# A hybrid decoder trunk on eight cores: the model behind the first layer's instruction order gets new durations and starts, and the order is searched anew

## The chip, the cores and the metric

The kernel runs as one program on the 8 cores of one Trainium2 chip. Each core computes the 128 output tokens that are its own, from the tokens up to and including them; the cores do not talk to each other. The time of a run is the device time of its slowest core in microseconds, and a kernel's time is the median over its runs. A core has a matrix engine (TensorE, PE in the rows), VectorE (DVE), ScalarE (ACT), GpSimd (POOL) and SyncE (SP), each with an instruction list of its own that it goes through in order; they meet through semaphores. DMA transfers are issued from the lists of SyncE (SPq) and ScalarE (ACTq).

## The reference

Two layers over 1024 tokens of width 1024, float32. Layer 0 is a gated DeltaNet with 8 heads of 128, cut:

```python
qkv, z, beta_logit, a_logit = split(x @ w_in)
qkv = silu(causal_conv(qkv, conv_w))              # 4 taps
q, k = l2norm(q) * DK ** -0.5, l2norm(k)          # chunks of 64 tokens in the reference
decay = exp(where(causal, gc_i - gc_j, -inf))     # gc: running sum of the gate
lmat = where(strict, (k * beta) @ k.T * decay, 0)
u, w = triangular_solve(lmat, [v * beta, k * beta * exp(gc)])
for each chunk:                                   # the scan
    v_new = u - w @ state
    o = q_dec @ state + qk @ v_new
    state = state * exp(g_last) + k_dec.T @ v_new
x = layernorm(ALPHA * x + (rmsnorm(o) * silu(z)) @ w_out)
```

Layer 1 is sliding-window attention with a window of 128, 16 query heads on 2 key heads, rotary embedding and learned sinks, a SiLU gate and an output projection, and again the residual with a layernorm.

## The kernel before

Each core projects its tokens' past (1024 tokens in two halves of 512) for the first layer, tile by tile: a tile is one head's keys, values or queries (128 columns of the weights, `k0` to `v7`), and `TILE_ORDER` is the order of the 24 tiles. A key or value tile gives two groups of matmuls, one per half; a query tile gives one, of 260 columns, since only the last 256 tokens need queries. A group is 24 matmuls (`project`, L821): 8 slices of the width times three passes, because float32 is split into a high and a low part and three of the products are kept. The weights of a tile are a slice: it is fetched into `w_raw`, its high part is copied by ScalarE (`high_half`, L550), its low part by VectorE (`low_half`, L559). Projected groups are evacuated by ScalarE (`evacuate`, L1224 and L1228), go through four convolution taps on VectorE (`piece`, L1446 and L1463) with a tanh on ScalarE (`gate_tanh`, L1235) ahead of the fourth.

Once its keys are there, a head goes through a chain: its keys are transposed on TensorE (`turn_keys`, L875), scaled on VectorE (`decayed_keys`, L1514), squared on ScalarE (`key_sums`, L1262), multiplied with themselves on TensorE (`key_products`, L883) and turned into matrices on VectorE (`matrices`, L1541). SyncE gathers and loads the diagonal blocks (L643, L652), GpSimd inverts them in 15 steps (L775, L778), SyncE scatters and gathers the result (L658, L666), VectorE transposes it (L1587), and TensorE, ScalarE and VectorE join the blocks in two joins and four levels (`join_halves`, L911 and L914; `level`, L934 to L949). The values go to memory and back for a transposition (`values_out`, L531; `values_in`, L536, four transfers on ScalarE's queue), and GpSimd scales them (L755) after the inversion of the same head. Then the head's scan runs over 8 chunks (L960, L974, L988 on TensorE; L1616, L1627 on VectorE; L1331 on ScalarE); even and odd heads have a scan buffer each, so two scans can overlap. The gate projection (L836) and the output projection (`out_head`, L1012) end the layer.

What order each engine's list has is not written by hand. `steps_of_first_layer` gives every step an engine, a queue, a cost in us and the steps that it needs; `plan` runs through them as a list scheduler: of the heads of all queues it takes the step that can begin first, by the engine's free time, the end of what it needs, a `LATENCY` and, for transfers, a `LANDING`; on a tie the earlier queue in the engine's list wins. The result (`PE_PLAN`, `ACT_PLAN`, `DVE_PLAN`, `SP_PLAN`) is fixed in the program; on the chip only the semaphores decide when a step starts, but never which is next. GpSimd's list is fixed by a loop: per head the root, the inversion with the next head's mask in it, and the scaling. The first steps, those of slices 0 and 1 and of the first two groups, are written out by hand ahead of the planned lists, among them the gate scalars (L804 on TensorE, L1473 to L1507 on VectorE), for which the input arrives in eight pieces (L1197 high part on ScalarE, L1423 low part on VectorE). The second layer is written out by hand throughout.

Of the kernel before, what the change touches and what calls it, by code (L numbers as in the profile page):

```python
# [58 lines left out]
    "k0 k1 q0 v0 v1 q1 v2 k2 k3 q2 v3 k4 "  # L59
    "q3 q4 v4 k5 v5 k6 v6 k7 v7 q5 q6 q7").split()]  # L60
# [57 lines left out]
START, LATENCY = 23.0, (0.1, 0.31)  # L118
LANDING = {"fetch": 4.5, "decays": 4.8, "vout": 4.0, "vin": 4.0, "gather": 3.9, "load": 3.0, "scatter": 2.3, "inverse": 3.2, "place": 2.8, "L": 0.35, "B": 0.35}


def steps_of_first_layer():

    def silu(kind, h):
# [3 lines left out]
              (("pe", "scan0 prep level scan1 halo query mm turn out"), ("act", "level gate fetch sq0 tail scan0 values decays sq1 scan1 tanh high end prep query"),  # L128
               ("dve", "scan0 prep turn scan1 piece level gate low tail query"), ("pool", "all"), ("sp", "out into"))
# [22 lines left out]
    for a in range(2):  # L152
        for i in range(8):
            add("pe", "mm", ("Z", a, i), 1.38, ("dve", "low", Z_AT + 4 * a + i // 2, 1),
                a and ("dve", "zt", 0, 1), not a and i == 0 and ("act", "end", NG - 1, 1))
    for h in range(GH):
        for t in (1, 0):
            add("pe", ("halo", "out")[t], ("out", h, t), 1.38, ("dve", "OG", TURN_OF[h], 1), ("dve", "low", OUT_AT[0] + h, 1),
                ("dve", "zt", 1, 1), ("dve", "KK", GH - 1, 1), t == 0 and ("pe", "out", h, 1))
    for n in range(OUT_AT[0] + GH + 2):  # L160
# [11 lines left out]
        for i in range(2):  # L172
            add("act", "high", ("high", n, i), 0.57 if n else 0.0, *((n >= 2 * RAW and ("act", "fetch", n, 0), free) if i == 0 else ()))
        for i in range(2):
            add("dve", "low", ("low", n, i), 0.66 if n > 1 else 0.0, ("act", "high", n, i))

    for h in range(GH):
# [14 lines left out]
        add("pe", "query", ("Q", h, 0), 0.7, silu("q", h), k1, h and ("dve", "Q", h - 1, 0))  # L192
# [3 lines left out]
        if h == 0:  # L196
            add("sp", "into", ("decays", 0, 0), 0.5, ("dve", "piece", 1, CONV_K - 1))
# [18 lines left out]
        add("pe", "level", ("B", h, 0), 0.55, ("dve", "T", h, 0), h and ("dve", "L", h - 1, 3))  # L216
        add("act", "level", ("B", h, 0), 0.35, ("pe", "B", h, 0))
        add("pe", "level", ("B", h, 1), 0.55, ("act", "B", h, 0))
# [6 lines left out]
        for c in range(NT):  # L225
            late = c >= W0
            if c:
                add("pe", scan, ("S", h, 3 * c), 0.22, ("dve", "ST", h, c - 1),
                    c == NT - 1 and ("dve", "OA", h, W0))
                add("dve", scan, ("RE", h, c), 0.35, ("pe", "S", h, 3 * c), ("pool", "scale", h, 0))  # L230
            add("pe", scan, ("S", h, 3 * c + 1), 0.22, *((("dve", "RE", h, c),) if c else
                (("dve", "L", h, 3), ("pool", "scale", h, 0), other >= 0 and ("dve", "OA", other, NT - 1))))
            add("act", scan, ("VN", h, c), 0.37, ("pe", "S", h, 3 * c + 1))
            add("pe", scan, ("S", h, 3 * c + 2), 0.22 * (1 + 2 * late - (c == NT - 1)), ("act", "VN", h, c),
# [1621 lines left out]
```

## Time and profile before

| what | us |
|---|---|
| median of 3 timed runs | 508.18 |
| the three runs | 508.18, 504.40, 515.31 |
| profiled execution | 503.26 |
| its span on core 2, the slowest | 501.2 |
| spans of all cores | 490.1 to 501.2 |
| PE busy | 463.9 (93%), 4289 matmuls |
| VectorE, ScalarE, GpSimd busy | 369.6, 259.5, 178.3 |
| chain that ended last | PE 65%, VectorE 13%, DMA 11% |

The span is the time from the first to the last instruction of a core; the profiled execution's own time lies 2.06 us above it. All rows are of core 2 unless they name another. A busy PE is not PE at its peak: a matmul's end is modelled, and consecutive matmuls overlap, so the work of one is read from the distance of starts or from the chain, not from its duration. PEclk is the granted clock as a share of 2.4 GHz. "Idle before" in a row is the time for which the engine did nothing just before that instruction, with what released it.

The first layer fills the span up to some 415 us: the projection of the tiles ends at 323, the output projection runs from 388 to 415, and the second layer follows.

### The profile page before, as it was taken

The numbers are of one execution on the slowest core, as the hardware profiler recorded it, in microseconds if no ns is written. First come the engines' busy times: TensorE is split into PE (matmuls) and PEld (weight loads), VectorE is DVE, ScalarE is ACT, GpSimd is POOL, SyncE is SP. The second block draws the span as 40 slices with busy tenths as digits, with TensorE's granted clock in tenths as the row PEclk, the third lists the DMA queues.
The fourth block names the chain that finished last, engine by engine and source line by source line (L and its number), as shares of the span: only waits on it lengthen the run. The fifth ranks groups of instructions, "written<-read, shape, count | busy, mean of one in ns | idle before, by whom it ended". The sixth has DMA issues, their size and how long they took to land.

```text
span 501.2 us, 11317 instructions; the slowest of 8 cores (490.1 to 501.2 us)
## 1 busy us (share of the span) xinstructions
PE 463.9 (93%) x4289; PEld 386.9 (77%) x4289; DVE 369.6 (74%) x769; ACT 259.5 (52%) x708; POOL 178.3 (36%) x324
## 2 busy tenths in 40 slices
PE   7897999799999799999999999989797999699993
PEld 6576888578888598788888879868685877598882
DVE  3756888768787688987788878975748559926874
ACT  4655756336655366554555457553434443657740
POOL 4001147581152480481263284450300002395710
PEclk9999999989999999999999999959898999999997
DMA  8624536913336525725334335457343945675411
GB/s 210 235 84 129 126 97 159 223 50 75 77 100 162 109 54 138 166 57 149 80 88 133 104 104 119 134 142 179 96 127 122 297 125 186 186 233 166 126 54 42
DMA packets 58918, 65.72 MB, mean 131 GB/s; under 512 B 37680, under 2 KB 44528, under 8 KB 58864
## 3 DMA queue, kind: packets, MB, share of 16 engines
q1 hardware_dynamic: 45024, 31.37, 24.9%
q10 hardware_dynamic: 13840, 33.63, 23.3%
q8 instruction: 34, 0.56, 0.5%
q14 instruction: 20, 0.16, 0.1%
HBM read 56.95 MB, written 6.98 MB: 128 GB/s over the span
## 4 chain that ended last, share of the span: by engine, by line
PE 65%; DVE 13%; DMA 11%; ACT 3%; issue 3%; POOL 3%; SPq 1%; ACTq 1%; DVEq 0%; POOLq 0%
PE ps L821 28%; PE ps L1012 4%; DVE w_lo L559 3%; PE ps L836 3%; PE ps L974 3%; PE ps L960 2%; PE ps L883 2%; PE ps L988 2%; PE ps L1063 2%; DMA v_turn<-v_tok 2%; PE ps L1178 2%; DMA v_tok<-in_xt 2%; DMA w_raw<-in_w_tiles 2%; POOL inverse L778 1%; DMA w_raw<-in_wa 1%
## 5 line engine op out<-in xcount | busy, mean ns | idle before, releaser
L821 PE MATMUL ps<-act_hi,w_hi 128*128 128x512 f32 (+1 forms) x320 | 123.1, 385 | 0.3 <-DVE w_lo L559 0.3
L821 PE MATMUL ps<-act_lo,w_hi 128*128 128x512 f32 (+1 forms) x320 | 123.1, 385 | 0.0
L821 PE MATMUL ps<-act_hi,w_lo 128*128 128x512 f32 (+1 forms) x320 | 123.1, 385 | 0.0
L1446 DVE SCALAR_TENSOR_TENSOR conv<-xs,convw,conv 128x512 f32<-128x512 f32 (+1 forms) x120 | 89.7, 748 | 11.0 <-ACT xs L1228 9.3
L550 ACT ACTIVATE w_hi<-w_raw 128x512 fp32r<-128x512 f32 x132 | 76.1, 622 | 34.9 <-PE ps L821 12.1
L559 DVE TENSOR_TENSOR w_lo<-w_raw,w_hi 128x512 fp32r<-128x512 f32 x102 | 69.0, 702 | 12.0 <-ACT w_hi L550 11.8
L775 POOL TENSOR_TENSOR rank<-inverse,blocks 128x24 f32<-128x24 f32 (+10 forms) x120 | 42.9, 357 | 79.1 <-DMA blocks<-blocks_in 65.7
L821 PEld LDWEIGHTS ps<-act_hi,w_hi 128*128 128x128 f32 x320 | 60.7, 190 | 8.7 <-DVE w_lo L559 1.0
L821 PEld LDWEIGHTS ps<-act_hi,w_lo 128*128 128x128 f32 x320 | 60.6, 189 | 8.1
L821 PEld LDWEIGHTS ps<-act_lo,w_hi 128*128 128x128 f32 x320 | 60.6, 189 | 8.0
L778 POOL TENSOR_TENSOR inverse<-inverse,rank 128x24 f32<-128x24 f32 (+10 forms) x120 | 47.3, 395 | 9.4
L559 POOL TENSOR_TENSOR w_lo<-w_raw,w_hi 128x512 fp32r<-128x512 f32 x30 | 38.8, 1330 | 31.8 <-ACT w_hi L550 31.8
L1331 ACT ACTIVATE v_new<-ps,sc_ssk 128x128 f32<-128x128 f32 x64 | 23.4, 365 | 51.4 <-PE ps L974 50.0
L755 POOL TENSOR_TENSOR v_tok<-v_tok,sc_rk 128x1024 f32<-128x1024 f32 x8 | 16.0, 2005 | 73.1 <-DMA v_tok<-v_turn 73.1
L1235 ACT ACTIVATE th<-conv 128x512 f32<-128x512 f32 (+1 forms) x40 | 23.4, 584 | 22.9 <-DVE conv L1446 22.5
L1224 ACT ACTIVATE conv<-ps,convw 128x512 f32<-128x512 f32 (+1 forms) x40 | 25.5, 637 | 17.7 <-PE ps L821 12.0
L1627 DVE SCALAR_TENSOR_TENSOR state<-state,sc_elast,ps 128x128 f32<-128x128 f32 x48 | 16.5, 344 | 20.0 <-PE ps L988 19.5
L1616 DVE SCALAR_TENSOR_TENSOR resid<-ps,sc_nexp,v_tok 128x128 f32<-128x128 f32 x56 | 19.3, 346 | 15.9 <-PE ps L960 15.7
L988 PE MATMUL ps<-v_new,k_dec 128*128 128x128 f32 x112 | 23.0, 287 | 3.2 <-ACT v_new L1331 3.2
L974 PE MATMUL ps<-resid,xT 128*128 128x128 f32 x112 | 24.0, 299 | 2.1 <-DVE resid L1616 1.9
L960 PE MATMUL ps<-state,kT 128*128 128x128 f32 x112 | 23.3, 292 | 1.7 <-DVE state L1627 0.9
L1262 ACT ACTIVATE ps<-ps 128x128 f32<-128x128 f32 x64 | 17.1, 267 | 14.2 <-DVE k_dec L1514 14.2
(246 smaller groups left out, 943.1 us busy)
## 6 DMA issues: line engine op xcount, KB each, us to landing
w_raw<-in_w_tiles ACTq DMA_DIRECT2D x23, 512.0 KB, 4.3
w_raw<-in_wb SPq DMA_DIRECT2D x16, 512.0 KB, 4.6
blocks<-blocks_in SPq DMA_DIRECT2D x32, 128.0 KB, 3.3
v_turn<-v_tok ACTq DMA_DIRECT2D x8, 512.0 KB, 3.9
v_tok<-v_turn ACTq DMA_DIRECT2D x32, 128.0 KB, 4.6
w_raw<-in_wa ACTq DMA_DIRECT2D x8, 512.0 KB, 4.8
w_raw<-in_a_w_out ACTq DMA_DIRECT2D x8, 512.0 KB, 4.1
w_raw<-in_b_w_out SPq DMA_DIRECT2D x8, 512.0 KB, 3.5
```

The source lines that it names most:

```text
L550: act.activation(w_hi[ring_slot(n)][:, cut], w_raw[raw_slot(n)][:, cut], ACT.Copy).then_inc(S["s_whi"], 1)
L559: low = eng.tensor_tensor(w_lo[ring_slot(n)][:, cut], w_raw[raw_slot(n)][:, cut], w_hi[ring_slot(n)][:, cut].bitcast(F32), ALU.subtract)
L775: inner.next(pool.tensor_tensor(part, solved[:, :, 0:rows, m:m + 1].broadcast_to([P, 2, rows, w]), near[:, :, m:m + 1, m + 1:16].broadcast ...
L778: last = pool.tensor_tensor(solved[:, :, 0:rows, m + 1:16], solved[:, :, 0:rows, m + 1:16], part, ALU.add)
L821: mm = pe.matmul(ps[:, g % 2, 0:WIDTH[g]], lhs[:, k * P:(k + 1) * P], rhs[:, k, cols], start=(i == 0), stop=(i == GROUP - 1))
L960: pe.matmul(scan.ks, kT[h % KEY_RING][:, c * P:(c + 1) * P], scan.state, start=True, stop=True)\
L974: pe.matmul(scan.y.rearrange("p (a i) -> p a i", a=4), xT[h % 2][:, c, :], rhs, start=True, stop=True).then_inc(S["s_y" + scan.tail], 1)
L988: pe.matmul(scan.su, k_dec[h % KEY_RING][:, c, :], scan.v_new, start=True, stop=True)\
L1224: act.activation(conv[b][:, :], ps[:, g % 2, CONV_K if kind == "q" else 0:WIDTH[g]], ACT.Copy, scale=convw[:, CONV_K - 1, tile:tile + 1])
L1235: act.activation(th[:, 0:conv[b].shape[1]], conv[b][:, :], ACT.Tanh).then_inc(S["s_th"], 1)
L1331: act.activation(scan.v_new, scan.y, ACT.Copy, scale=sc["cj"][:, h, b:b + 1])\
L1446: ins = dve.scalar_tensor_tensor(conv[b][:, :], xs[b][:, first:first + wide], convw[:, k, tile:tile + 1], conv[b][:, :], ALU.mult, ALU.add)
```

## The change

The durations in the model are set to others, the engines get beginnings of their own in place of one common beginning, and the ends of the steps that are written out by hand are given as constants (`EARLY`). The orders of tiles and of queues are others. In the hand-written beginning the split of slice 1 moves behind the seventh input piece on ScalarE and VectorE, and the high part of slice 2 stands ahead of the second tanh on ScalarE, where before it was part of the planned list. No instruction is added or taken away.

```diff
-    "k0 k1 q0 v0 v1 q1 v2 k2 k3 q2 v3 k4 "
-    "q3 q4 v4 k5 v5 k6 v6 k7 v7 q5 q6 q7").split()]
+    "k0 k1 v0 v1 q0 v2 q1 k2 q2 k3 q3 k4 "
+    "q4 v3 v4 q5 k5 v5 k6 k7 v6 v7 q6 q7").split()]
...
-START, LATENCY = 23.0, (0.1, 0.31)
-LANDING = {"fetch": 4.5, "decays": 4.8, "vout": 4.0, "vin": 4.0, "gather": 3.9, "load": 3.0, "scatter": 2.3, "inverse": 3.2, "place": 2.8, "L": 0.35, "B": 0.35}
+START, LATENCY = {"pe": 36.5, "act": 38.3, "dve": 39.0, "pool": 20.0, "sp": 38.6}, (0.1, 0.31)
+EARLY = {"mm": (23.0, 29.0, 36.5), "end": (24.6, 33.8), "tanh": (28.4, 38.3), "piece": (31.2, 39.0), "high": (9.5, 21.6, 37.3), "low": (10.4, 22.5),
+         "decays": (38.6,)}
+LANDING = {"fetch": 4.5, "decays": 4.8, "vout": 4.0, "vin": 4.0, "gather": 3.9, "load": 3.0, "scatter": 2.7, "inverse": 4.2, "place": 2.8, "L": 0.35, "B": 0.35}
...
-              (("pe", "scan0 prep level scan1 halo query mm turn out"), ("act", "level gate fetch sq0 tail scan0 values decays sq1 scan1 tanh high end prep query"),
-               ("dve", "scan0 prep turn scan1 piece level gate low tail query"), ("pool", "all"), ("sp", "out into"))
+              (("pe", "scan1 turn scan0 level prep out query halo mm"), ("act", "values level scan0 sq1 fetch tanh end sq0 scan1 prep gate high tail decays query"),
+               ("dve", "gate level prep query turn scan1 low scan0 piece tail"), ("pool", "all"), ("sp", "out into"))
...
-            add("pe", "mm", ("Z", a, i), 1.38, ("dve", "low", Z_AT + 4 * a + i // 2, 1),
+            add("pe", "mm", ("Z", a, i), 1.58, ("dve", "low", Z_AT + 4 * a + i // 2, 1),
...
-            add("pe", ("halo", "out")[t], ("out", h, t), 1.38, ("dve", "OG", TURN_OF[h], 1), ("dve", "low", OUT_AT[0] + h, 1),
+            add("pe", ("halo", "out")[t], ("out", h, t), 1.53, ("dve", "OG", TURN_OF[h], 1), ("dve", "low", OUT_AT[0] + h, 1),
...
-        add("sp", "into", ("load", h, 0), 1.7, ("sp", "gather", h, 0), h and ("pool", "inv", h - 1, 1))
-        add("sp", "out", ("scatter", h, 0), 2.4, ("pool", "inv", h, 1))
+        add("sp", "into", ("load", h, 0), 2.0, ("sp", "gather", h, 0), h and ("pool", "inv", h - 1, 1))
+        add("sp", "out", ("scatter", h, 0), 2.7, ("pool", "inv", h, 1))
...
-        add("sp", "out", ("place", h, 0), 1.9, ("dve", "X", h, 0), h > 1 and ("pe", "S", h - 2, 22))
+        add("sp", "out", ("place", h, 0), 2.7, ("dve", "X", h, 0), h > 1 and ("pe", "S", h - 2, 22))
...
-        add("pe", "level", ("B", h, 0), 0.55, ("dve", "T", h, 0), h and ("dve", "L", h - 1, 3))
+        add("pe", "level", ("B", h, 0), 0.7, ("dve", "T", h, 0), h and ("dve", "L", h - 1, 3))
...
-            add("pe", "level", ("L", h, i), (0.45, 0.4, 0.35, 0.35)[i],
+            add("pe", "level", ("L", h, i), (0.65, 0.63, 0.7, 0.68)[i],
...
-                add("pe", scan, ("S", h, 3 * c), 0.22, ("dve", "ST", h, c - 1),
+                add("pe", scan, ("S", h, 3 * c), 0.245, ("dve", "ST", h, c - 1),
...
                 if n == 5:
                     gates_out(0)
+                if n == 6:
                     high_slice(act, 1)
...
+            high_slice(act, 2)
             gate_tanh(1)
...
-                elif kind == "high" and a > 1:
+                elif kind == "high" and a > 2:
...
-                if n == 5:
+                if n == 6:
                     low_slice(dve, 1)
```

Left out are the same edits of other durations: 0.22 to 0.245 for the rest of the scan, 0.7 to 0.75 for a query product, 0.22 to 0.3 for a turned output, 0.55 to 0.7 for the second join, 0.5 to 2.4 for the first load of the decays, and zeros and a 2.8 that stood in for the hand-written steps. In `plan` a step that has an entry in `EARLY` ends at that time and takes none of its engine's, and an engine that has done nothing yet is free from its own `START`. The 0.4 of issuing the four value loads (`vin`) and the 4.0 of their landing stay.

## Rows read from the trace of the kernel before

**Rows 1.** Busy time by stretch, core 2: us, PE, PEld, DVE, ACT, POOL, PEclk, DMA, GB/s

```profile
180.00:310.00 130.00, 129.97 (x1448) 109.15 (x1448) 106.58 (x241) 71.12 (x226) 58.76 (x119) 1.00 0.44 112
```

**Rows 2.** The same in slices of 10 us, core 2, around the waits

```profile
100.00:110.00 10.00, 10.00 (x173) 7.86 (x173) 7.63 (x13) 3.19 (x6) 8.52 (x20) 0.85 0.25 66
...
320.00:330.00 10.00, 8.17 (x191) 6.77 (x191) 9.69 (x24) 5.61 (x17) 8.28 (x23) 0.91 0.57 159
330.00:340.00 10.00, 9.55 (x58) 8.14 (x55) 6.55 (x16) 4.73 (x15) 3.12 (x8) 0.58 0.37 101
...
350.00:360.00 10.00, 7.12 (x167) 5.64 (x167) 7.40 (x16) 4.93 (x11) 4.93 (x3) 0.95 0.48 128
360.00:370.00 10.00, 10.00 (x64) 7.81 (x63) 3.99 (x9) 2.16 (x5) 0.00 (x0) 0.71 0.17 54
...
380.00:390.00 10.00, 7.79 (x37) 6.35 (x38) 7.80 (x23) 2.82 (x9) 0.00 (x0) 0.83 0.47 165
```

**Rows 3.** Chain that ended last, core 2: start us, us, what

```profile
230.91 1.39 PE ps L821 x6
...
254.08 0.61 PE ps L949 x16
```

**Rows 4.** PE's waits by name, core 2: us in total, times, longest

```profile
PE ps L883 <- ACT ps L1262: 3.1, 2, 1.8
```

**Rows 5.** Timeline of PE, core 2: start, us, instruction, [idle before <-releaser]

```profile
23.86 0.42 PE L804 MATMUL ps<-act_hi,wg 128*32 128x512 f32 x1 [1.08 <-DVE act_lo L1423]
...
97.64 0.73 PE L911 MATMUL ps<-xr,nT 16*32 16x16 f32 x64 [3.26 <-DVE xr L1587]
...
168.41 0.49 PE L988 MATMUL ps<-v_new,k_dec 128*128 128x128 f32 x2 [2.26 <-ACT v_new L1331]
```

**Rows 6.** Timeline of PE on core 0, the first solved block

```profile
95.77 0.73 PE L911 MATMUL ps<-xr,nT 16*32 16x16 f32 x64 [0.90 <-DVE xr L1587]
```

**Rows 7.** Busy time by stretch, core 0, around that block

```profile
90.00:112.00 22.00, 20.99 (x316) 16.16 (x315) 16.39 (x29) 9.90 (x24) 16.81 (x34) 1.00 0.51 127
```

**Rows 8.** Timeline of ScalarE, core 2 (ACTq is its queue issuing transfers)

```profile
20.45 1.15 ACT L550 ACTIVATE w_hi<-w_raw 128x512 fp32r<-128x512 f32 x2 [0.54 <-DMA w_raw<-in_w_tiles]
...
38.21 0.63 ACT L1235 ACTIVATE th<-conv 128x512 f32<-128x512 f32 x1 [2.11 <-DVE conv L1446]
...
163.87 2.94 ACTq L536 DMA_DIRECT2D v_tok<-v_turn  x4
```

**Rows 9.** Timeline of VectorE, core 2, early lists and taps

```profile
41.90 1.29 DVE L559 TENSOR_TENSOR w_lo<-w_raw,w_hi 128x512 fp32r<-128x512 f32 x2 [1.13 <-ACT w_hi L550]
...
168.14 1.54 DVE L1446 SCALAR_TENSOR_TENSOR conv<-xs,convw,conv 128x512 f32<-128x512 f32 x2 [3.07 <-ACT xs L1228]
...
169.85 2.24 DVE L1446 SCALAR_TENSOR_TENSOR conv<-xs,convw,conv 128x512 f32<-128x512 f32 x1
```

**Rows 10.** Timeline of SyncE's queue, core 2, head 0's inverse going out

```profile
85.85 3.10 SPq L658 DMA_DIRECT2D blocks_out<-inverse  x4
```

**Rows 11.** Timeline of GpSimd, core 2: scaling of values, inversion of head 7

```profile
169.63 1.92 POOL L755 TENSOR_TENSOR v_tok<-v_tok,sc_rk 128x1024 f32<-128x1024 f32 x1 [15.36 <-DMA v_tok<-v_turn]
...
319.80 0.24 POOL L775 TENSOR_TENSOR rank<-inverse,blocks 128x30 f32<-128x30 f32 x1 [11.35 <-DMA blocks<-blocks_in]
```

**Rows 12.** Timeline of VectorE, core 2, last heads of the first layer

```profile
283.57 0.68 DVE L1463 SCALAR_TENSOR_TENSOR vT<-th,conv 128x512 f32<-128x512 f32 x1
...
293.82 1.25 DVE L1579 STREAM_TRANSPOSE v_tok<-vT 128x1024 f32<-128x1024 f32 x1 [0.83 <-PE ps L974]
...
300.24 0.85 DVE L1608 COPY xT<-ps 64x256 f32<-64x256 f32 x2 [0.41 <-PE ps L949]
301.02 0.68 DVE L1463 SCALAR_TENSOR_TENSOR kT<-th,conv 128x512 f32<-128x512 f32 x1
...
308.28 1.64 DVE L1541 SCALAR_TENSOR_TENSOR nT<-ps,sc_beta,decay 128x128 f32<-128x128 f32 x6
...
329.61 0.41 DVE L1572 TENSOR_TENSOR aT<-ps,decay_w 128x256 f32<-128x256 f32 x1
```

More of the change, by code:

```diff
@@ L137, in steps_of_first_layer @@
         for q in range(0, GROUP, STEP):
-            add("pe", "mm", ("mm", g, q), 0.0 if g == 0 else 0.228 * STEP * part,
+            add("pe", "mm", ("mm", g, q), 0.228 * STEP * part,
                 *((("dve", "low", n, 1), g > 1 and ("act", "end", g - 2, 1)) if q == 0 else ()))
         same = [m for m in range(g) if GROUPS[m][2] == b]
-        add("act", "end", ("end", g, 0), 0.1 + 0.5 * part + (2.8 if g == 1 else 0), ("pe", "mm", g, GROUP - STEP),
+        add("act", "end", ("end", g, 0), 0.1 + 0.5 * part, ("pe", "mm", g, GROUP - STEP),
             same and ("dve", "piece", same[-1], CONV_K - 1), b == 1 and ("act", "end", g - 1, 1))
@@ L172, in steps_of_first_layer @@
         for i in range(2):
-            add("act", "high", ("high", n, i), 0.57 if n else 0.0, *((n >= 2 * RAW and ("act", "fetch", n, 0), free) if i == 0 else ()))
+            add("act", "high", ("high", n, i), 0.57, *((n >= 2 * RAW and ("act", "fetch", n, 0), free) if i == 0 else ()))
         for i in range(2):
-            add("dve", "low", ("low", n, i), 0.66 if n > 1 else 0.0, ("act", "high", n, i))
+            add("dve", "low", ("low", n, i), 0.66, ("act", "high", n, i))
     for h in range(GH):
@@ L191, in steps_of_first_layer @@
         add("dve", "turn", ("VT", h, 0), 1.25, silu("v", h), h > 1 and ("pe", "S", other, 22))
-        add("pe", "query", ("Q", h, 0), 0.7, silu("q", h), k1, h and ("dve", "Q", h - 1, 0))
+        add("pe", "query", ("Q", h, 0), 0.75, silu("q", h), k1, h and ("dve", "Q", h - 1, 0))
         add("act", "query", ("Q", h, 0), 0.65, ("pe", "Q", h, 0))
@@ L196, in steps_of_first_layer @@
         if h == 0:
-            add("sp", "into", ("decays", 0, 0), 0.5, ("dve", "piece", 1, CONV_K - 1))
+            add("sp", "into", ("decays", 0, 0), 2.4, ("dve", "piece", 1, CONV_K - 1))
             add("pool", "all", ("mask", 0, 0), 1.4, ("sp", "decays", 0, 0))
@@ L215, in steps_of_first_layer @@
         add("dve", "level", ("T", h, 0), 0.5, ("sp", "inverse", h, 0), h and ("pe", "L", h - 1, 3))
[L216 removed]
+        add("pe", "level", ("B", h, 0), 0.7, ("dve", "T", h, 0), h and ("dve", "L", h - 1, 3))
         add("act", "level", ("B", h, 0), 0.35, ("pe", "B", h, 0))
[L218 removed]
+        add("pe", "level", ("B", h, 1), 0.7, ("act", "B", h, 0))
         add("dve", "level", ("X", h, 0), 1.3, ("pe", "B", h, 1))
         for i in range(4):
[L221 removed]
+            add("pe", "level", ("L", h, i), (0.65, 0.63, 0.7, 0.68)[i],
                 (("dve", "X", h, 0), ("act", "L", h, 0), ("dve", "L", h, 1), ("act", "L", h, 2))[i], i == 3 and ("sp", "place", h, 0))
@@ L257, in outputs @@
         add("dve", "tail", ("OG", n, 0), 0.58 * (hi - lo), ("dve", "zt", 1, 1), ("pool", "F", SET_OF_TURN[n], 0))
-        add("pe", "turn", ("OT", n, 0), 0.22 * (hi - lo), ("dve", "OG", n, 0), n and ("dve", "OG", n - 1, 1), ("dve", "L", GH - 1, 3))
+        add("pe", "turn", ("OT", n, 0), 0.3 * (hi - lo), ("dve", "OG", n, 0), n and ("dve", "OG", n - 1, 1), ("dve", "L", GH - 1, 3))
         add("act", "tail", ("OT", n, 0), 0.6, ("pe", "OT", n, 0))
@@ L287, in plan @@
                 continue
-            ready = max([free.get(key[0], START)] + [ends[d] + LATENCY[key[0] == "pe"] + (LANDING.get(d[1], 0) if d[0] != "dve" and (d[0], d[1][0]) not in (("act", "L"), ("act", "B")) else 0) for d in after])
+            ready = max([free.get(key[0], START[key[0]])] + [ends[d] + LATENCY[key[0] == "pe"] + (LANDING.get(d[1], 0) if d[0] != "dve" and (d[0], d[1][0]) not in (("act", "L"), ("act", "B")) else 0) for d in after])
             if best is None or (round(ready, 3), rank) < best[0]:
@@ L294, in plan @@
         at[key] += 1
-        ends[step] = free[key[0]] = start + cost
+        early = EARLY.get(step[1], ())
+        if key[0] != "act" or step[1] != "decays":
+            early = early[step[2]:step[2] + 1]
+        else:
+            early = ()
+        if early:
+            ends[step] = early[0]
+        else:
+            ends[step] = free[key[0]] = start + cost
         order[key[0]].append(step[1:])
```

4 lines of the change are left out of this document (2 added, 2 removed).

## The prediction

> **What bounds the kernel now.** I read TensorE (PE) by stage first, then its clock and idle time in slices, its waits by name, their places in its timeline, and there the lists of the engines it waits for. From 180 to 310 us PE is busy for 129.97 of 130.00 us [rows 1]: orders can win nothing there but time for work elsewhere. What is lost lies before and after. In slices of 10 us [rows 2] one minus the PEclk column is matmul time lost to a lower granted clock, ten minus the PE column is idle. The price of work: six projection matmuls of 512 columns take 1.39 us [rows 3], 0.232 each, so a group of 24 is 5.56 us; a query group, of 260 columns in the same proportion, 2.83. By name, the costly waits are for work that the planner put at a fixed place in PE's list before it was ready: 3.1 us for the key products [rows 4], 3.26 us for the first solved block at 97.64, 2.26 us at 168.41, 1.08 us at 23.86 [rows 5].
>
> The clock makes a long wait dearer. Behind the 3.26 us at 97.64 the slice 100 to 110 has 0.85 of full clock [rows 2]: part of it ran at the 1.2 GHz level, and 1.5 us of work went. On core 0 the same wait was 0.90 us [rows 6], and its clock stayed at 1.00 from 90 to 112 [rows 7]. In the tail, idle time is 1.8 + 0.5 + 2.9 + 0 + 2.2 = 7.4 us and the lower clock costs 0.9 + 4.2 + 0.5 + 2.9 + 1.7 = 10.2, summed over the five slices from 320 on: 17.6 [rows 2].
>
> So what the change can win back is some 1.1 + 3.1 + 4.8 + 2.3 + 17.6 = 29 us. The second layer's list is not touched.
>
> **Part 1: slice 1 is split after the seventh input piece.** ScalarE waits 0.54 us for slice 1's transfer, splits it in 1.15 [rows 8], and only then takes the last two input pieces; VectorE's low halves stand in the same order. PE feeds the input gates from these pieces and waits 1.08 us at 23.86 [rows 5]. Slice 1 is first used by the third group, long after, so the work that is moved is hidden behind PE's first two groups; without them the 1.15 us would come back. Gain: 1.1 us (bounds 0 and 1.7, transfer and split together).
>
> **Part 2: slice 2's high part ahead of the second tanh, and engines begun at their own times.** The old model starts every engine at 23.0; its list so puts two low slices ahead of the first decayed keys, the second of them at 41.90, after 1.13 us of waiting for ScalarE, for 1.29 us [rows 9]. The squares on ScalarE and then the key products on PE await those keys: the 3.1 us of [rows 4]. ScalarE stands idle for 2.11 us just before that tanh at 38.21 [rows 8]; the split of slice 2, 1.15 us like slice 1's, moves into that time and is hidden. If that cover were gone it would cost the 1.15 again. The new model knows when the first steps are ready, and VectorE takes key preparation before slices of equal readiness. No transfer is added. Gain: 2.9 us (bounds 0 and 3.1).
>
> **Part 3: durations.** For one head PE's four level steps go from 1.55 to 2.66 us. A row has 0.61 us for the last of them [rows 3], which was 0.35 and is now 0.68. With 23 scan steps at 0.025 more and two joins at 0.15 the old plan had PE ahead of the chip by 1.11 + 0.58 + 0.30 = 2.0 us a head, and by 16 x 0.20 and 16 x 0.15 more in the two projections behind. For the first solved block the old figures give 2.4 + 2.3 + 1.1 + 3.2 = 9.0 us from the inversion to the step that PE awaits, the new 2.7 + 2.7 + 1.1 + 4.2 = 10.7. The trace has the first transfer issued at 85.85 [rows 10] and PE behind the block at 97.64: 11.8, with one transposition in it. Placed 1.7 us later, the wait falls to about 1.6, nearer to core 0's 0.90 than to 3.26, so I take full clock behind it: 1.7 + 1.5 = 3.2 us (bounds 0 and 4.8).
>
> What stays wrong: issuing the four value loads is 0.4 us in both models, and took 2.94 us of ScalarE's queue at 163.87 [rows 8]. Queued behind it were an eviction and a scan's new values, for which PE waited the 2.26 us at 168.41. I take 0 for this (bounds 0 and a gain of 2.3).
>
> **Part 4: tile order.** All query tiles but q6 and q7 now come before k5. From what follows each tile: k7 comes earlier by two groups less one query group, 8.3 us of PE; k5 and k6 later by 2.8; v6 later by 14; v7 by 2.8; v3 by two groups and two query groups, 17. From 283.57, when v6 was ready, to 301.02, when k7 was [rows 12], two groups ran: 11.1 of 17.5 us, 64%, so k7 comes some 13 us earlier on the clock. Now head 7's matrices are made at 308.28 and its inversion starts at 319.80, after GpSimd idled 11.35 us for its blocks [rows 11]; the output projection hangs on that chain. The matrices also await head 5's last level, copied at 300.24 [rows 12]; they can come about 6 us earlier, not 13. And q5, third from last now, has its product masked only at 329.61 [rows 12], and scan 5, which needs it, holds up head 7's values; in the new order q5 is long done. I take 5 us of the tail, near those 6, since part of what they free may go into other waits (bounds 0 and 17.6).
>
> A new list has new waits too. I put 2 us for them (bounds 0 and 9.6, two waits such as that at 97.64 with its clock).
>
> **Sum.** 1.1 + 2.9 + 3.2 + 0 + 5 - 2 = 10.2 us. The profiled execution took 503.26 us, 501.2 of it span, so 493.1. The timed runs have a median of 508.18 and a lowest of 504.4, 4.9 and 1.1 above it; I add the mean of these, 3.0, and predict **496.0 us**, 2.4% below the median.
>
> A row speaks against constant durations: a convolution tap on VectorE took 2.24 us at 169.85, where two just before took 1.54 together [rows 9], while GpSimd scaled values from 169.63 for 1.92 us [rows 11]. The Trainium skill (SBUF — State Buffer, "Who interferes with whom") says that a VectorE instruction with two inputs in SBUF contends with a GpSimd instruction that reads SBUF, and that the second to issue waits in full; the trace agrees, since 2.24 us ends the tap 0.54 us behind GpSimd's end. By that rule alone, as an estimate, eight heads would lengthen taps by 8 x 1.5 = 12 us wherever a list puts them together, and the time would stay at 508 if all of it reached PE.
>
> **Rivals.**
> *All of the tail opens:* the clock is kept up too, 12 us instead of 5: 489. For it: 10.2 of the 17.6 are clock. Against: heads 6 and 7 end in scans with little beside them. 0.10.
> *Only the first 60 us improve:* v6, 14 us of PE later, delays head 6's scaling, which stands ahead of head 7's inversion in GpSimd's list. The slack is 293.82 - 283.57 = 10.2 us on VectorE [rows 12] and 11.35 on GpSimd [rows 11], together 21.6; the delay is 14 / 0.64 = 22 less the 4 gained early. Another 4 us late and the tail gives nothing; with the wait at 97.64 coming back elsewhere 4 us are gained: 502. 0.20.
> *The change does not do what it says:* one set of waits is traded for another, because loads that hold ScalarE for 2.94 us, and lengthened taps, stay out of the model. Four more waits like the 2.26 give 493.1 + 9 + 3 = 505. 0.10.
> *Slower, the slack goes:* from 180 to 310 nothing waits, maybe since PE was planned 2 us a head too far ahead, so that what it needs was always there. With true durations each head's first block sits at its mean landing; a late one costs up to 3.26 + 1.5 = 4.8 us. Three of the seven later heads late cancel the gain; four give 493.1 - 2 + 19.2 + 3 = 513, five 518. Against: the new 10.7 us is close to the 11.8 seen, and the wait came at 97.64 alone of eight. 0.15.
>
> **Chances.** The forecast has 0.45, with its own range of 490 to 501 (0.34 under 498, 0.11 above). About 2%, 10 us, is what a measurement of this kernel can tell from no change. Faster: 0.34 + 0.10 = 0.44. Slower: 0.07 of the last rival's 0.15. Within: the rest, 0.49. Under 486 I leave 0.05, above 509 about 0.12, so the range is 486 to 509.
>
> **What would show it.** Part 1: PE's wait for the input gates near 24 is under 0.5 us. Part 2: no wait for the key products near 45 and 50. Part 3: the first solved block is waited for under 2 us, at full clock behind. Part 4: head 7's inversion starts before 310, and less clock is lost past 320. I am wrong if PE idles between 180 and 310, or if head 7's inversion waits for head 6's scaling.

## The result and the profile after

The changed kernel took 517.25 us in the median of five runs (512.59 to 522.13), the kernel before 508.18 beside it: a ratio of 1.0186, 95% interval 1.0125 to 1.0246. The forecast was 496.0 us, a gain of 2.4%. It was wrong in sign and outside its range. Some runs of every kernel have a lower clock on one die and are longer; the ratios compare the others alone.

The profiled execution took 512.59 us, its span 510.6 on core 5; spans by core go from 491.4 to 510.6, their mean from 496.4 to 502.7. Both profiled executions lie some 5 us under their medians, so they can be set side by side. Busy time by stretch on core 5, columns as in [rows 1]:

```profile
40.00:50.00 10.00, 10.00 (x58) 8.65 (x57) 7.85 (x18) 8.60 (x32) 3.27 (x2) 1.00 0.40 113
...
100.00:110.00 10.00, 9.85 (x125) 8.04 (x126) 7.23 (x15) 5.14 (x16) 8.44 (x22) 1.00 0.11 17
...
170.00:180.00 10.00, 5.90 (x145) 5.18 (x145) 5.32 (x10) 1.89 (x11) 5.95 (x10) 0.66 0.35 59
180.00:310.00 130.00, 124.57 (x1427) 103.84 (x1428) 102.21 (x230) 68.05 (x209) 55.53 (x123) 0.99 0.41 96
320.00:330.00 10.00, 8.16 (x178) 7.12 (x178) 6.68 (x12) 4.37 (x11) 3.43 (x2) 1.00 0.44 123
330.00:340.00 10.00, 8.21 (x138) 7.12 (x140) 8.49 (x19) 5.56 (x15) 8.53 (x20) 0.82 0.45 120
...
360.00:370.00 10.00, 9.39 (x157) 7.16 (x155) 6.90 (x12) 3.09 (x7) 5.59 (x3) 0.51 0.46 127
...
380.00:390.00 10.00, 7.48 (x38) 5.80 (x37) 7.96 (x18) 4.42 (x10) 0.00 (x0) 0.88 0.23 73
```

The stretch from 180 to 310, full to 0.03 us in [rows 1], has 5.4 us of idle time; 170 to 180 lost 4.1 us to a wait, and its clock was 0.66 of full. Past 320 the lower clock has moved to other slices than in [rows 2]; the sums below tell whether it grew. TensorE's (PE's) timeline on core 5, which answers to [rows 5]:

```profile
24.46 0.42 PE L814 MATMUL ps<-act_hi,wg 128*32 128x512 f32 x1 [0.30 <-DVE act_lo L1435]
...
75.37 0.47 PE L831 MATMUL ps<-act_hi,w_hi 128*128 128x512 f32 x1 [2.85 <-ACT xs L1239]
...
174.10 1.05 PE L921 MATMUL ps<-xr,nT 16*32 16x16 f32 x64 [5.21 <-DVE xr L1599]
...
250.79 0.37 PE L924 MATMUL ps<-xc,u 32*32 32x16 f32 x22 [3.19 <-issue]
```

Two of the old waits are gone, 1.08 us at the input gates and 3.26 us at head 0's block. Three new ones stand there: for an evacuation, for head 2's block, and one without a semaphore. Summed over all eight cores and divided by eight, up to the end of the output projection, PE's losses are (idle time, then one minus the granted clock times the time; us):

| stretch | before | after | difference | forecast |
|---|---|---|---|---|
| 0 to 60 | 8.2 + 1.3 | 4.1 + 0.0 | -5.4 | parts 1 and 2: -4.0 |
| 60 to 160 | 3.1 + 1.7 | 2.6 + 0.6 | -1.6 | part 3: -3.2 |
| 160 to 315 | 1.4 + 0.0 | 6.6 + 4.5 | +9.7 | new waits: +2 |
| 315 to the end | 8.5 + 7.0 | 8.7 + 10.7 | +3.9 | part 4: -5 |

The sum, +6.6, is close to the +6.3 of the mean span; idle time at the lower clock is counted in both columns, 0.8 us of it before and 1.1 after. In sum PE waits hardly longer than before (idle time 21.2 to 22.0 us), since what the first 60 us gave, 160 to 315 took. What grew is the time lost at the lower clock, from 10.0 to 15.8 us: 4.5 of it behind new waits between 160 and 315, which had run at 1.00, and 3.7 more in the tail, where the idle time hardly changed. Of the 6.6 us of idle time between 160 and 315, 3.0 are waits for head 2's first block and 1.4 are stops like that at 250.79.

Where the 5.21 us at head 2's block come from shows in the transfers of 148 to 176 us on core 5. Line, engine, count, size of one, median us to landing; first before, then after:

```profile
w_raw<-in_w_tiles ACTq DMA_DIRECT2D x2, 512.0 KB, 3.7
...
v_tok<-v_turn ACTq DMA_DIRECT2D x4, 128.0 KB, 3.3
...
xc<-blocks_out SPq DMA_DIRECT2D x1, 128.0 KB, 4.4
```

```profile
w_raw<-in_w_tiles ACTq DMA_DIRECT2D x2, 512.0 KB, 7.5
...
v_tok<-v_turn ACTq DMA_DIRECT2D x4, 128.0 KB, 8.6
...
xc<-blocks_out SPq DMA_DIRECT2D x1, 128.0 KB, 10.5
```

The same transfers, now bunched: head 2's inverse (`xc`) takes 10.5 us instead of 4.4. And GpSimd's timeline answers to [rows 11]:

```profile
326.57 2.06 POOL L765 TENSOR_TENSOR v_tok<-v_tok,sc_rk 128x1024 f32<-128x1024 f32 x1 [20.17 <-DMA v_tok<-v_turn]
328.60 2.09 POOL L774 TENSOR_TENSOR sc_rk<-sc_rk,powers 128x8 f32<-128x8 f32 x1
330.66 0.73 POOL L785 TENSOR_TENSOR rank<-inverse,blocks 128x30 f32<-128x30 f32 x1
```

Head 6's scaling waits 20.17 us for its values, and head 7's inversion starts behind it at 330.66 instead of 319.80.

### The profile page after: what moved, and what is told of

Read it like the earlier page. It is cut to its first block, busy times and chain, and to the rows that moved or that the text cites. A ratio compares the mean times of both kernels' runs of the same rounds, so it can differ in the third digit from the quotient of the medians.

```text
span 510.6 us, 11317 instructions; the slowest of 8 cores (491.4 to 510.6 us)
## 1 busy us (share of the span) xinstructions
PE 467.1 (91%) x4289; PEld 390.9 (77%) x4289; DVE 371.8 (73%) x769; ACT 259.0 (51%) x708; POOL 175.7 (34%) x324
## 4 chain that ended last, share of the span: by engine, by line
PE 47%; DMA 18%; DVE 18%; issue 5%; POOL 4%; ACT 4%; SPq 2%; ACTq 1%; DVEq 0%; POOLq 0%
PE ps L831 18%; PE ps L846 4%; DVE conv L1458 4%; DVE w_lo L569 4%; DMA v_turn<-v_tok 3%; DMA xc<-blocks_out 3%; DMA nT<-in_xt 3%; DMA blocks_in<-nT 2%; PE ps L1073 2%; DMA w_raw<-in_wa 2%; PE ps L1188 2%; PE ps L984 2%; PE ps L1022 2%; PE ps L970 2%; POOL inverse L788 2%
## 5 line engine op out<-in xcount | busy, mean ns | idle before, releaser
L831 PEld LDWEIGHTS ps<-act_hi,w_hi 128*128 128x128 f32 x320 | 60.7, 190 | 12.1 <-issue 3.0
L785 POOL TENSOR_TENSOR rank<-inverse,blocks 128x24 f32<-128x24 f32 (+10 forms) x120 | 41.4, 345 | 53.1 <-DMA blocks<-blocks_in 36.0
L788 POOL TENSOR_TENSOR inverse<-inverse,rank 128x24 f32<-128x24 f32 (+10 forms) x120 | 45.3, 377 | 9.4
L984 PE MATMUL ps<-resid,xT 128*128 128x128 f32 x112 | 23.3, 299 | 2.5 <-DVE resid L1628 2.3
L998 PEld LDWEIGHTS ps<-v_new,k_dec 128*128 128x128 f32 x112 | 19.9, 204 | 6.8 <-ACT v_new L1343 4.1
L970 PEld LDWEIGHTS ps<-state,kT 128*128 128x128 f32 x112 | 20.0, 201 | 5.7 <-DVE state L1639 3.0
```

Of the source, the lines that this page charges most:

```text
L785: inner.next(pool.tensor_tensor(part, solved[:, :, 0:rows, m:m + 1].broadcast_to([P, 2, rows, w]), near[:, :, m:m + 1, m + 1:16].broadcast ...
L788: last = pool.tensor_tensor(solved[:, :, 0:rows, m + 1:16], solved[:, :, 0:rows, m + 1:16], part, ALU.add)
L831: mm = pe.matmul(ps[:, g % 2, 0:WIDTH[g]], lhs[:, k * P:(k + 1) * P], rhs[:, k, cols], start=(i == 0), stop=(i == GROUP - 1))
L970: pe.matmul(scan.ks, kT[h % KEY_RING][:, c * P:(c + 1) * P], scan.state, start=True, stop=True)\
L984: pe.matmul(scan.y.rearrange("p (a i) -> p a i", a=4), xT[h % 2][:, c, :], rhs, start=True, stop=True).then_inc(S["s_y" + scan.tail], 1)
L998: pe.matmul(scan.su, k_dec[h % KEY_RING][:, c, :], scan.v_new, start=True, stop=True)\
```

## The experiments

The theories were: O, the tile order costs the time; Q, the queues' priorities do; S, the true durations do, as they take TensorE's lead away. Each undoes something of the change. Every ratio is to the kernel before on the same chip.

**hand.** Model and order of before, plus the hand-placed edits and the new beginnings:

```diff
-START, LATENCY = 23.0, (0.1, 0.31)
+START, LATENCY = {"pe": 36.5, "act": 38.3, ...}, (0.1, 0.31)
+EARLY = {"mm": (23.0, 29.0, 36.5), ...}
...
+                if n == 6:
                     high_slice(act, 1)
...
+            high_slice(act, 2)
             gate_tanh(1)
...
-                if n == 5:
+                if n == 6:
                     low_slice(dve, 1)
```

> The kernel before with only the hand-placed edits: slice 1 split after the seventh piece, slice 2's high part ahead of tanh(1), and the model's own beginnings for engines and first steps (its tables of early ends). Order of tiles, priorities of queues, durations and landings stay those of before. All theories agree that the last input-gate wait (before 1.08 to 2.3 us by core) and the idle time of TensorE between 40 and 60 us (before 1.8 to 3.9 us) go, so about 4 us less in the first 60 us. Theory S (true durations take away the lead that the model gave TensorE's work): only 13 us of later beginnings are in it, most of the lead stays, 502 to 506 us. Theory O (the order of tiles is what costs) and theory Q (the priorities are what costs): 502 to 506 us too. A fourth, that the gain of the beginning is given back whatever follows: 507 to 510 us.

Measured: 1.0173 (1.0116 to 1.0229). A miss for every theory: instead of 4 us gained, 9 lost.

**new_dur_only, old_order, old_prio.** The changed kernel with order and priorities of before, or with one of them:

```diff
-    "k0 k1 v0 v1 q0 v2 q1 k2 q2 k3 q3 k4 "
+    "k0 k1 q0 v0 v1 q1 v2 k2 k3 q2 v3 k4 "
...
-              (("pe", "scan1 turn scan0 level prep out query halo mm"), ...
+              (("pe", "scan0 prep level scan1 halo query mm turn out"), ...
```

> The changed kernel with the order of tiles and the priorities of before: new durations and landings, new beginnings, hand-placed edits. Theory S: the model's first layer ends at 399.7 instead of 384.7 with the old durations, the joins come just when the blocks are due, stalls of 3 to 5 us at a few heads with half rate behind them: 513 to 518 us. Theory O: order of tiles of before, so head 7's values come before its inversion needs GpSimd: 502 to 507 us. Theory Q: priorities of before: 502 to 507 us.

> The changed kernel with the order of tiles of before alone (k0 k1 q0 v0 ..., v6 ahead of k7); new durations, new priorities. Theory O: head 7's inversion starts by about 318 instead of 330.7 and the transfers of 153 to 172 us spread out, 503 to 509 us. Theory S: stalls at the joins remain, 513 to 519 us. Theory Q: 514 to 519 us.

> The changed kernel with the queues' priorities of before alone; new durations, new order of tiles. Theory Q: the waits on ScalarE (3 us at 75 us, 3.3 at 185, 2.9 at 208 by core) go, 504 to 509 us. Theory O: head 6's scaling still waits for v6 ahead of head 7's inversion, 514 to 520 us. Theory S: 513 to 519 us.

Measured: 1.0018 (0.9972 to 1.0063), 1.0100 (1.0051 to 1.0150) and 1.0029 (0.9995 to 1.0063). S falls: true durations with the old order and priorities cost nothing. The priorities cost 0.8% on the old order, where the intervals of the two runs still overlap, and 1.6% on the new one, where they don't; the order costs nothing without them.

**moves_old_plan.** Only the hand-placed edits, with START and everything else as before.

> The kernel before with the hand-placed edits alone (slice 1 split after the seventh piece, slice 2's high part ahead of tanh(1)); model, beginnings, order of tiles and priorities stay, so every other instruction stands where it stood before. Theory H (the hand-placed edits are worth their 4 us, and what made the run with the model's new beginnings 1.7% slower is the order that these beginnings made): 503 to 507 us, ratio 0.990 to 0.998. Theory G (what the first 60 us give, later joins take back whatever the order, since GpSimd and the transfers set them): ratio 0.998 to 1.003. Theory B (the edits themselves cost later): above 1.003.

Measured: 1.0002 (0.9966 to 1.0038), theory G. PE's waits on core 7 from 40 to 110 us (total, times, longest):

```profile
PE ps L911 <- DVE xr L1589: 8.0, 1, 8.0
PE ps L883 <- ACT ps L1264: 3.1, 2, 1.8
```

The key products still wait their 3.1 us of [rows 4]; moving slice 2 by hand didn't do it. And the first block is waited for longer, though its inversion ended earlier, since the inverse landed after 7.6 us on this core against 4.9 before.

**act_prio_old, old_dur.** The changed kernel with ScalarE's priorities of before; with the durations and landings of before:

```diff
-("act", "values level scan0 sq1 fetch tanh end sq0 scan1 prep gate high tail decays query")
+("act", "level gate fetch sq0 tail scan0 values decays sq1 scan1 tanh high end prep query")
```

```diff
-LANDING = {..., "scatter": 2.7, "inverse": 4.2, ...}
+LANDING = {..., "scatter": 2.3, "inverse": 3.2, ...}
```

> The changed kernel with ScalarE's priorities of before alone; TensorE's and VectorE's stay new. With all three undone the loss between 160 and 260 us fell from 10.8 to 3.6 us (idle time and half clock, mean over cores) and the ratio from 1.019 to 1.003. Theory A (values first and decays last on ScalarE bunch the transfers at 160 to 174 us, so that head 2's first block lands after 10.5 us instead of 4.4): this run keeps most of that, ratio 1.002 to 1.008. Theory P (TensorE's and VectorE's priorities do it): ratio 1.013 to 1.020, the wait before head 2's first block stays near 5 us.

> The changed kernel with the durations and landings of before (beginnings, order of tiles, priorities and hand-placed edits stay new). Theory S (true durations take away the lead): the wait before head 2's first block shrinks under 2 us, ratio 1.005 to 1.012. Otherwise (order of tiles and priorities cost it): ratio 1.014 to 1.025.

Measured: 1.0234 (1.0183 to 1.0285) and 1.071 (1.0662 to 1.0758). With ScalarE's old priorities the loss from 160 to 260 us does fall, from 10.6 to 4.3 us, but the time does not: 60 to 160 and the end lose more. Old durations under the new order are the worst of all runs.

**scale6_late, scale6_planned.** Rival 2 by itself: GpSimd's scaling of head 6 behind head 7's inversion; in the second the model knows it.

```diff
-                scale_values(h)
+                if h == 7:
+                    scale_values(6)
+                if h != 6:
+                    scale_values(h)
```

> The changed kernel with GpSimd's scaling of head 6's values moved behind head 7's inversion; all else as in the changed kernel. Theory O (head 6's scaling, which waits for v6, holds head 7's inversion): the inversion starts at 315 to 318 instead of 330.7 us, head 7's first block comes 10 us earlier, and of TensorE's losses between 350 and 400 us (5 us more than before, mean over cores) most goes: 511 to 514 us against 517.3 of the changed kernel, ratio to before 1.006 to 1.012. Theory C (another chain, such as the scans themselves or the clock, sets the end): 516 to 519 us, though the inversion starts earlier.

> As the run with head 6's scaling behind head 7's inversion, with the model told of it too, so that SyncE, VectorE and TensorE place head 7's first block for it (in the model 320 instead of 327 us). Theory O (the end's loss is head 7's inversion held by head 6's values): head 7's block comes 8 to 12 us earlier than in the changed kernel (355.4 us on its slowest core), ratio 1.006 to 1.013. Theory C (another chain sets the end): ratio 1.014 to 1.020.

Measured: 1.0154 (1.0104 to 1.0205) and 1.0178 (1.0127 to 1.0229). GpSimd on core 4 of the second:

```profile
321.52 0.24 POOL L786 TENSOR_TENSOR rank<-inverse,blocks 128x30 f32<-128x30 f32 x1 [12.15 <-DMA inverse<-blank]
335.29 1.91 POOL L766 TENSOR_TENSOR v_tok<-v_tok,sc_rk 128x1024 f32<-128x1024 f32 x1
```

Head 7's inversion starts 9 us earlier in the mean of the cores (315.0 against 324.2), and the loss behind 315 falls from 19.4 to 16.3 us. Its inverse lands 11 us earlier (336.7 against 347.8), but VectorE's list takes it up only 4 us earlier (344.2 against 348.2): 7.5 us of the gain lie unused. The time does not follow by more than the intervals.

**late2, both_fixed.** Two transfers moved out of the bunch, alone and with scale6_planned:

```diff
+LATER = [("fetch", 17, 0), ("vin", 2, 0)]
+ACT_PLAN = [s for s in ACT_PLAN if s not in LATER]
+i = ACT_PLAN.index(("B", 2, 0)) + 1
+ACT_PLAN[i:i] = LATER
```

> The changed kernel with two of ScalarE's transfers, head 2's values into tokens' order and the fetch of slice 17, issued behind ScalarE's copy in head 2's first join (about 175 us) instead of ahead of head 2's inverse (162 to 165 us). Nothing else is moved. Theory A (too many transfers at once between 155 and 174 us are why head 2's block lands after 10.5 us): the block lands in 4.5 to 7 us, the wait before it falls from 5 to 1 or 2 us, no half clock from 160 to 200 us, so of the 10.8 us lost between 160 and 260 us some 5 go: ratio to before 1.006 to 1.013. Theory P (the join is planned too early and something else holds it): the wait stays 4 to 6 us, ratio 1.015 to 1.022.

> Both of the above together. If the two losses are separate and both understood, the sum of their gains: ratio 0.996 to 1.006, near the kernel before. If a wait that is taken away comes back at the next join, 1.010 to 1.018.

Measured: 1.0255 (1.0213 to 1.0297) and 1.0187 (1.0144 to 1.0230). Theory A is right about the landing (9.3 us in the changed kernel, 6.2 in late2, mean of the cores) and wrong about the time, and both_fixed lies above both of its ranges. Core 1 of late2: the transfers of 148 to 176 us, then ScalarE, GpSimd and PE in time:

```profile
xc<-blocks_out SPq DMA_DIRECT2D x1, 128.0 KB, 6.3
```

```profile
184.30 1.86 ACT L1292 ACTIVATE decay<-decay,sc_ngc 128x128 f32<-128x128 f32 x6 [7.09 <-POOL decay L763]
...
188.63 0.77 ACT L1340 ACTIVATE uT<-ps 64x256 f32<-64x256 f32 x2
```

```profile
176.07 1.92 POOL L769 TENSOR_TENSOR v_tok<-v_tok,sc_rk 128x1024 f32<-128x1024 f32 x1 [24.02 <-DMA v_tok<-v_turn]
...
179.74 0.23 POOL L789 TENSOR_TENSOR rank<-inverse,blocks 128x30 f32<-128x30 f32 x1
...
183.17 1.09 POOL L763 TENSOR_SCALAR_AFFINE_SELECT decay<-decay 128x1024 f32<-128x1024 f32 x1
```

```profile
189.44 1.12 PE L963 MATMUL ps<-xT,uT 64*64 64x64 f32 x16 [5.64 <-ACT uT L1340]
```

Read it from the last row back. PE waits 5.64 us for a copy on ScalarE. The copy stands behind head 4's decays, which wait 7.09 us for GpSimd's mask. The mask is part of head 3's inversion, and that stands behind the scaling of head 2's values, late by our own edit. Over the eight cores the wait for head 2's first block fell from 3.0 us to 0.0, and a wait of 5.0 to 6.3 us for that copy appeared on every one of them; in both_fixed it is 4.5 to 6.3 us.

**dur_old_start.** new_dur_only with START and the first steps' costs of before.

> The kernel before with the hand-placed edits and the new durations and landings, but the model's beginnings of before; order of tiles and priorities of before. With the beginnings of before and the old durations the ratio was 1.000, with new beginnings and old durations 1.017, with both new 1.002. Theory D (true durations help whatever the beginnings): 0.980 to 0.992. Theory R (each new order of the lists is a new draw, within 2% either way, that the model's end doesn't tell): anywhere from 0.995 to 1.02, without relation to the model's 397.3 us.

Measured: 1.0091 (1.0056 to 1.0125). So beginnings and durations only go together: both old 1.0002, beginnings alone 1.0173, durations alone 1.0091, both new 1.0018.

**The margin.** From the landing of a head's inverse to VectorE's transposition of it, the mean over heads 1 to 7 and all cores is 4.6 us before and 1.3 after. The new priorities have "level" second in VectorE's list instead of sixth, which would let a join go as soon as the model lands its block; VectorE's string was not undone alone. One constant, the landing of "inverse", takes margin away or adds it:

```diff
-LANDING = {..., "inverse": 4.2, ...}    # after; after_margin4: 8.2, after_margin6: 10.2
-LANDING = {..., "inverse": 3.2, ...}    # before; before_margin_less: 0.0, before_margin4: 7.2
```

> The kernel before with one constant changed: an inverse is taken to land after 0.0 us instead of 3.2, so that its order starts the first blocks about 3 us earlier against their landing; the model's end stays (375.9 against 376.3 us). Theory M: margins fall from 4.6 to 1 or 2 us, waits of 2 to 5 us at some heads with half clock behind them, ratio 1.008 to 1.03. Theory R: 0.99 to 1.02. Theory L: ratio 1.000.

> The kernel before with 7.2 us instead of 3.2 for the landing of an inverse: margins some 4 us wider, above all for heads 0, 4 and 7, where the kernel before has 0.0, 0.9 and 3.6 us; the model's end 379.6 against 376.3 us. Theory M: the wait of 3 to 4 us for head 0's block at 97 us and the half clock behind it go, ratio 0.985 to 0.998. Theory R: 0.99 to 1.02. Theory L: 1.006 to 1.01.

> The same with 10.2 us for the landing: margins 6 us wider than in the changed kernel, model's end 398.6 us. Theory M: ratio 0.993 to 1.008, as before or a little better where the joins have begun to be too late for the scans. Theory R: 1.00 to 1.03. Theory L: ratio 1.02 to 1.03.

> The changed kernel with one constant of its model changed: an inverse is taken to land after 8.2 us instead of 4.2, so that the planned order starts each head's first block some 4 us later against its landing; the model's own end rises from 394.3 to 406.2 us. Theory M (the margin between a block's landing and the place where TensorE's order asks for it is what counts; in the changed kernel 1.3 us on average over heads 1 to 7, before 4.6): margins of 4 to 6 us, little idle time from 160 to 260 us, ratio 0.997 to 1.008. Theory R (each order is a new draw): anything from 1.00 to 1.03, and margins don't tell. Theory L (the model's end tells): 12 us more, ratio 1.03 or over.

Measured: before_margin_less 1.0159 (1.0113 to 1.0205), before_margin4 1.0215 (1.0138 to 1.0293), after_margin6 1.0181 (1.0134 to 1.0228); after_margin4's times spread from 517.2 to 550.8 us and give no ratio; its margin is 5.8 us, and its shortest time lies 1.7% above the 508.5 us of the kernel before beside it. PE's waits on core 5, first before_margin_less from 60 to 420 us, then after_margin6 from 315 to 420:

```profile
PE ps L988 <- ACT v_new L1331: 9.1, 2, 7.9
PE ps L911 <- DVE xr L1587: 7.6, 3, 5.5
```

```profile
PE ps L1011 <- DVE o_all L1563: 3.1, 1, 3.1
PE ps L924 <- issue: 2.9, 1, 2.9
PE ps L924 <- ACT u L1325: 2.9, 1, 2.9
```

Less margin made first blocks late, as theory M had it, head 0's most (5.5 us here). But the longest wait, 7.9 us at 392.70, is for a scan's new values, and half of what before_margin_less loses lies behind 315 (from 15.5 to 23.3 us). More margin emptied 160 to 315 us (from 11.1 to 6.9 us lost in after_margin6) and filled the end (from 19.4 to 29.4). Scans that start later may find no projection left beside them; that was not tried.

**before_late1, before_late1_kk.** Single waits taken from the list of before, on moves_old_plan:

```diff
+LATER = [("vin", 1, 0), ("fetch", 10, 0)]    # behind ("B", 0, 0), as in late2
+for step, spot in ((("KK", 0, 0), ("mm", 3, 22)), (("KK", 0, 1), ("mm", 4, 16))):    # _kk alone
+    PE_PLAN.remove(step)
+    PE_PLAN.insert(PE_PLAN.index(spot) + 1, step)
```

> The kernel before with the hand-placed edits, its order untouched but for two transfers of ScalarE: head 1's values into tokens' order and the fetch of slice 10 are issued behind the copy in head 0's first join (98 us) instead of ahead of it (92 and 94 us), where head 0's inverse lands after 5.4 us on average and TensorE waits 4 to 8 us. Theory K (a wait taken away without a new order is gained): landing about 4 us, wait 2 to 3 us shorter and less half clock behind it, ratio 0.990 to 0.997. Theory T (the next join takes it back): 0.998 to 1.004. If the issues, 2.4 us of ScalarE's time behind the copy, hold the join's next copy: over 1.004.

> The same, and in TensorE's order the two halves of head 0's key products stand three and six projection steps later, so that the projection fills what TensorE now waits for ScalarE's key sums (1.8 and 1.2 us at 42.7 and 47.9 us). Theory K: another 2 to 3 us, ratio 0.984 to 0.993. Theory T: 0.997 to 1.004, the wait at head 0's first block grows by what is gained.

Measured: 0.9960 (0.9916 to 1.0004) and 0.9974 (0.9926 to 1.0021). In before_late1 head 0's inverse lands after 2.6 us in the mean instead of the 5.4 of moves_old_plan, but the wait for it falls only from 4.2 to 3.4 us. On core 7:

```profile
xc<-blocks_out SPq DMA_DIRECT2D x1, 128.0 KB, 2.5
```

These are the two fastest variants, and neither is shown to beat the kernel before.

| kernel | ratio | margin, us |
|---|---|---|
| before_late1, _kk, moves_old_plan | 0.996 to 1.000 | 3.7 to 4.6 |
| new_dur_only, old_prio, dur_old_start, old_order | 1.002 to 1.010 | 3.5 to 5.2 |
| hand | 1.017 | 5.5 |
| before_margin4, after_margin6 | 1.018 to 1.022 | 9.2, 9.4 |
| after, late2, both_fixed, scale6_late, scale6_planned, act_prio_old, before_margin_less | 1.015 to 1.026 | 1.3 to 3.0 |
| old_dur | 1.071 | 1.9 |

## Why the prediction was wrong

**Part 1 held:** the gate wait is 0.30 us, and all waits at the gates fall from 3.4 to 2.4 in the mean of the cores. **Part 2 held, by one of its two edits.** No key product waits between 40 and 60 us on any core. The slice moved by hand left 2.4 of the 3.1 us there (moves_old_plan, mean of the cores); with the engines' own beginnings added, at old durations, nothing was left (hand). **Part 3 got its gain for another reason and lost part of it.** Head 0's block is no longer waited for (2.9 us before in the mean) and 100 to 110 runs at 1.00. But new durations on the old tile order still wait 2.5 us (new_dur_only), and old durations on the new order 0.7 (old_dur): it is the tile order that took this wait away. And a wait of 2.85 us at 75.37, 1.7 in the mean, gave part of it back. There ScalarE's evacuation stands behind head 1's decays:

```profile
71.11 0.40 ACT L1288 ACTIVATE decay<-decay,sc_ngc 128x128 f32<-128x128 f32 x1 [5.14 <-POOL decay L759]
...
74.65 0.58 ACT L1239 ACTIVATE xs<-ps 128x512 f32<-128x512 f32 x1
```

This is the mechanism of late2 once more: work on ScalarE held by GpSimd's mask.

**The step that failed is "I put 2 us for" new waits, and with it part 4's "I take 5 us of the tail".** The new waits cost 9.7 us between 160 and 315, 4.5 of them by the clock, just past the 9.6 that I had as its bound; the tail lost 3.9 us. Of the two alarms I had named, both rang: PE idles between 180 and 310, and head 7's inversion waits for head 6's scaling. Rival 2's delay thus happened as described, though undoing it wins little: the ratio is 1.0154 or 1.0178, within the interval of 1.0186. Part 4 was also too large without it: with the delay undone head 7's inversion starts at 315.0 in the mean, 3.4 us earlier than the 318.4 of before, and not before 310. The rival "the slack goes" came nearest, with a chance of 0.15 and with the wrong reason. True durations don't take the slack: they leave a margin of 5.1 us and a ratio of 1.0018 under the old order and priorities. The priorities found by the new search take it, from 5.2 to 1.3 us on the new tile order (old_prio to the changed kernel) and from 5.1 to 3.5 on the old one (new_dur_only to old_order). Beyond the key preparation of part 2 I gave these strings no term.

In the stretch that was full in [rows 1] blocks had time to spare: at six of eight heads they had landed 3.6 to 7.0 us before the list came to them. That this kept it full is not shown by itself; with less margin the list of before lost 5.2 us from 160 to 315 instead of 1.4 (before_margin_less). A search that minimizes its model's end may spend just that margin, since a model with constant landings sees no use in it. In the changed kernel `xc` took 3.1 to 9.3 us by head, in the mean of the cores, against a constant 4.2. The Trainium skill (DMA: Bandwidth & Descriptors, "Issuing engines are not separate DMA queues") says that transfers issued from different engines run on the same 16 DMA engines and interleave. The trace agrees: SyncE's gather of head 2's inverse fell from 9.3 to 6.2 us, in the mean of the cores, when ScalarE's two transfers were moved.

The row that spoke against constant durations is there again, on VectorE and GpSimd:

```profile
214.79 3.05 DVE L1458 SCALAR_TENSOR_TENSOR conv<-xs,convw,conv 128x256 f32<-128x256 f32 x3
```

```profile
214.96 2.07 POOL L765 TENSOR_TENSOR v_tok<-v_tok,sc_rk 128x1024 f32<-128x1024 f32 x1 [24.65 <-DMA v_tok<-v_turn]
```

Three short taps take 3.05 us beside a scaling of values. The middle one takes 2.02 of them, where such a tap with no GpSimd work beside it took 0.47 in the mean, and it ends 0.29 us behind the scaling. The Trainium skill (SBUF — State Buffer, "Who interferes with whom") has VectorE and GpSimd lock each other out of a shared pair of ports, and the trace agrees. But PE's next idle time is 0.43 us at 219.21, so the 12 us of that estimate did not reach it here.

**What stays open.** That the new priorities on the new tile order cost the 1.6% is shown by undoing them (old_prio); by what waits they do is not. ScalarE's string is not it alone (act_prio_old), and TensorE's and VectorE's were not undone one by one. No single wait is the cause: none that was taken away brought a gain clear of the intervals, and most came back at a later join or in the tail. Too little margin goes with a loss (before_margin_less), too much as well, and each of these runs also reshuffled the rest of the list, so margin alone is not isolated. Nor does a margin as wide as before's suffice: hand, with 5.5 us, is 1.7% slower. Why was not followed further; its losses lie from 60 to 160 (12.1 us, 6.5 of them the wait for head 0's block) and behind 315 (30.5).

## What to carry to other kernels

A full stretch in a profile may be full because its operands come early, which here is likely but not isolated; before letting a planner tighten it, measure from landing to use, head by head, and the spread of the landings. Model time ranks orders poorly at the 2% level: the model put the changed order's first layer at 394.3 us and new_dur_only's at 399.7, the chip had them the other way round. When a wait is taken away, read what the next engine in the same join was waiting for before counting the gain.

## What was not expected of the hardware

The wait of 3.19 us at 250.79 has no semaphore behind it: PE stops after 42 of 64 small matmuls. The transfers of 246 to 251 us on core 5 have one packet of the instruction queue:

```profile
q8 instruction: 1, 0.02, 1.4%
```

It ran from 248.14 to 249.29, and PE went on 1.50 us later. It is not one core's accident. Between 30 and 420 us the traces of all runs have 68 stops of PE of 0.7 to 3.6 us that no semaphore explains, and every one ended 1.2 to 1.6 us behind a 16 KB packet of this queue. A core's trace has 8745 instructions of PE and 34 such packets. Counted in PE's list, any two of the 68 stops lie a whole multiple of 256 instructions apart, give or take one, and as many packets of the queue lie between them. That PE waits there for its next instructions fits all 68; no run took such a stop away. The kernel before has none of these on any core, the changed kernel five, 1.4 us in the mean of the cores. They are not what made it slower by themselves: new_dur_only has 1.2 us of them at a ratio of 1.0018.

Also dear was ScalarE's issuing of transfers. In late2 on core 1, one fetch and four value loads, 0.06 + 0.4 us in the model, kept it from work for 2.79 us:

```profile
169.46 2.58 ACTq L550 DMA_DIRECT2D v_tok<-v_turn  x4
172.14 0.31 ACT L1355 ACTIVATE gates_sum<-o_all 128x128 f32<-128x128 f32 x1 [2.79 <-issue]
```
